# Input projection in eight k-chunks with the ada product woven into all but the first

## What was changed

The projection groups that went over two halves of k (eight groups over the lower, four over the upper, four more in stage B) become eight chunks j of four k-tiles. In each chunk eight groups of two slabs are computed; VectorE adds their four banks to sums in `PSUMS` (on-chip, in the place of x). x is read again from memory, chunk by chunk, into `HT`. Only the 32 ada slabs of chunk 0 come ahead of the projection; the other 224 are loaded by the ScalarE queue and woven in, one pair of slabs (a "quad" of 4 k-tiles) after each weight slab, somewhat denser at first. Stage B has whole `b_g` groups only. The S5 input matrix is scaled from 32-column factors in the last chunk, with 16 transposing matmuls, in place of 1064-column operations at the start; the GpSimd tables begin after the last chunk.

```diff
+def quads_after(n):
+    if n < 12:
+        return list(range(n + n // 3, n + n // 3 + (2 if n % 3 == 2 else 1)))
+    return [n + ADA_LEAD] if n + ADA_LEAD < 16 * (NJ - 1) else []      # NJ = 8, ADA_LEAD = 4
+def sum_at(j):
+    return 6 if j == 0 else 4
 # sync engine
-            with sp.Fori(1, 2 * ADA_1 * SPG // (2 * RING)) as r:
-                for n in range(2 * RING):
-                    sp.wait_ge(ada_used, r * 2 * RING + n + 1 - 2 * RING)
-                    sp.dma_start(ADA[:, n], a["ada"][r * 2 * RING + n]).then_inc(ada_landed[n], 16)
+            for n in range(2 * RING, 2 * SPG):
+                sp.wait_ge(ada_used, n + 1 - 2 * RING)
+                sp.dma_start(ADA[:, n % (2 * RING)], a["ada"][n]).then_inc(ada_landed[n % (2 * RING)], 16)
...
+            for n in range(SLAB_A - 2 * RING):
+                j, idx = divmod(n, SPC)                                 # SPC = 16
+                sp.wait_ge(w_lo_done, n + RING + 1)
+                sp.dma_start(RAW[:, n % RING], a["w"][n + 2 * RING]).then_inc(w_landed[n % RING], 16)
+                if idx == 2 and j < NJ - 1:
+                    sp.wait_ge(h_lo_done, j + 1 + 1)
+                    sp.dma_start(HT[:], a["x"][:, CK * (j + 1):CK * (j + 2), :]).then_inc(ht_in, 16)
 # TensorE
-            with pe.Fori(0, ADA_J - ADA_1) as jj:
-                for part in range(2):
-                    for c in range(SPH):
-                        for sl in (2 * c, 2 * c + 1):
-                            pe.wait_ge(adax_landed[sl % RING], 128 * jj + 64 * part + 16 * (sl // RING + 1))
-                            ada_slab(part, sl, ADAX[:, sl % RING])
-                        if c % 2 == 0:
-                            pe.wait_ge(h_lo_done, c // 2 + 1 + 1)
-                        slab((2 * jj + part) * SPH, c, KT // 2, 2 * jj + part, H_HI, H_LO, T)
-                    ada_sum(jj + ADA_1, part)
+            for j in range(NJ):
+                pe.wait_ge(h_lo_done, j + 1 + 1)
+                for c in range(SPC):
+                    g = c // 2
+                    slab(SPC * j, c, CK, N_P * j + g, H_HI, H_LO, T, k0=CK * j, c0=2 * g)
+                    if j < NJ - 1 and c == sum_at(j):
+                        ada_sum(j + 1, 0)
+                    if j < NJ - 1 and c == 12:
+                        ada_sum(j + 1, 1)
+                    for quad in quads_after(SPC * j + c):
+                        for m in (2 * quad, 2 * quad + 1):
+                            pe.wait_ge(adax_landed[m % RING], 16 * (m // RING + 1))
+                        ada_quad(quad % 16 // 8, quad % 8, (ADAX[2 * quad % RING], ADAX[(2 * quad + 1) % RING]))
+                    if j == NJ - 1 and c == 6:
+                        pe.wait_ge(lhs_ready, 1)
+                        pe.wait_ge(ms_in, 16 * 3)
+                        # 16 transposing matmuls of LHS against IDENT, then frfi_done
...
-            with pe.Fori(0, N_B // 2) as i:
-                for c in range(SPH):
-                    slab(SLAB_B + i * SPB, c, KT // 2, Q_B + 2 * i, H_HI, H_LO, T, k0=KT // 2)
+            with pe.Fori(0, N_B) as i:
                 for c in range(SPG):
-                    slab(SLAB_B + i * SPB + SPH, c, KT, Q_B + 2 * i + 1, H_HI, H_LO, T)
+                    slab(SLAB_B + i * SPG, c, KT, Q_B + i, H_HI, H_LO, T)
 # ScalarE
+            for j in range(NJ):
+                for c in range(AHEAD, AHEAD + SPC):
+                    hi(SPC * j, c)
+                    for quad in quads_after(SPC * j + c - RING) if SPC * j + c >= RING else ():
+                        for m in (2 * quad + RING, 2 * quad + RING + 1):
+                            if m < 2 * SPG * (ADA_J - 1):
+                                act.wait_ge(ada_used, 2 * SPG + m + 1 - RING)
+                                act.dma_start(ADAX[m % RING][:], a["ada"][2 * SPG + m]).then_inc(
+                                    adax_landed[m % RING], 16)
+                    if j < NJ - 1 and c == sum_at(j) + 3:
+                        acc_copy(j + 1, 0)
+                    if j < NJ - 1 and c == 15:
+                        acc_copy(j + 1, 1)
+                    if j < NJ - 1 and c == 17:
+                        h_hi(j + 1)
             tables(0, 0)
-            act.wait_ge(bank_free, 4 * (Q_U + N_U) + 4)
-            act.wait_ge(sg_cleared, 1)
+            act.wait_ge(bank_free, 4 * Q_A + 4)
+            act.wait_ge(sg_cleared, 2)
+            act.wait_ge(bb_ready, 1)
+            act.wait_ge(ms_in, 16 * 3)
 # VectorE
+            def gather(j, g):
+                q, nb_next = N_P * j + g, SPC * j + 2 * g + 2
+                if j == NJ - 1 and g < 4:
+                    dve.wait_ge(part_free, 1)
+                    if g:
+                        dve.wait_ge(part_out, 16 * g)
+                for b in range(BLK):
+                    bank_ready(q, b, nb_next)
+                    had, had_few = PSUMS[:, g, b, :], PSUMSS[:, g, b]
+                    if j == 0:
+                        nc.vector.tensor_copy(had, M[:, b, 0:T]).then_inc(bank_free, 1)
+                        continue
+                    if j < NJ - 1:
+                        tt(had, had, M[:, b, 0:T], ADD).then_inc(bank_free, 1)
+                        continue
+                    ... # last chunk: the sum goes to PART_B (spilled), CST or SG, in two adds
+            for j in range(NJ):
+                for c in range(AHEAD, AHEAD + SPC):
+                    lo(SPC * j, c)
+                    if c % 2 == 0:
+                        gather(j, (c - 4) // 2)
+                    if j < NJ - 1 and c == 11:
+                        h_tmp(j + 1)
+                    if j < NJ - 1 and c == 16:
+                        h_rows(j + 1)
+                    if j < NJ - 1 and c == 17:
+                        h_low(j + 1)
...
 # GpSimd
+            for n in range(4):
+                wait(bank_free, 4 * (N_P * (NJ - 1) + n) + 8)
+                pool.dma_start(part_b[n], PART_B[:]).then_inc(part_out, 16)
+            wait(part_out, 16 * 4)
+            wait(bank_free, 4 * Q_A + 4)
             nc.gpsimd.memset(SG[:, :, TP:SW:DS + 1], 0.0).then_inc(sg_cleared, 1)
+            nc.gpsimd.memset(CST[:, :, TP:SW:DS + 1], 0.0).then_inc(sg_cleared, 1)
             wait(bb_ready, 1)
+            wait(ms_in, 16 * 3)
             frac(0, 0)
             frac(1, 1)
```

More of the change, by code:

```diff
@@ L42 @@
 RING = 4
-SPH = SPG // 2
 SPGG = W_C // P // 2
-N_P, N_U, N_A, N_G, N_B, N_O = 8, 4, 8, 2, 8, 8
-SLAB_U = N_P * SPH
-SLAB_A = SLAB_U + N_U * SPH
+NJ, SPC = 8, 16
+CK = KT // NJ
+N_P, N_A, N_G, N_B, N_O = 8, 8, 2, 4, 8
+SLAB_A = NJ * SPC
 SLAB_G = SLAB_A + N_A * SPG
 SLAB_B = SLAB_G + N_G * SPGG
-SPB = SPH + SPG
-SLAB_O = SLAB_B + N_B // 2 * SPB
+SLAB_O = SLAB_B + N_B * SPG
 SLABS = SLAB_O + N_O * SPG
-Q_U = N_P
-Q_A = Q_U + N_U
+Q_A = NJ * N_P
 Q_G = Q_A + N_A
@@ L58 @@
 ADA_J = 8
-ADA_1 = ADA_J // 2
+ADA_LEAD = 4
 SW = TP + DB * (DS + 1)
@@ L71 @@
 NST = 32
-REP = 8 * P + NST + 8
+NTS = NST + 8
 TWO_PI = 6.283185307179586
@@ L154, in build @@
         MOD = at("mod", take(108), 3, BLK, 9)
-        MAGF = at("s5_mag_turn", take(80), 2, NST + 8)
+        MAGF = at("s5_mag_turn", take(80), 2, NTS)
+        FRFI = at("s5_fr_fi", take(80), 2, NTS)
         TURN = at("s5_turn", take(1), 1)
@@ L163, in build @@
         s = o
[L165 to L168, removed]
+        ADAX = [at(f"ada_ring_x{n}", off, 2, COLS) for n, off in enumerate(
+            (o_h + 28 * T, o_h + (KT + 28) * T, s + 4160, s + 5184))]
+        SQ = at("x_sq", o_h + 8 * T, 2, 4 * T)
+        SQA = at("x_sqa", o_h + 16 * T, 4 * T)
+        PSUMS = at("partial", o_act, N_P, BLK, T)
+        T0 = at("s5t", s, 14, NTS)
+        SPT = at("softplus_tmp", s + 14 * NTS, 4, 16)
         BB = at("s5_bb", s, 8, 2, P)
@@ L171, in build @@
         BBU_HI = at("s5_bb_unit_hi", s + 2304, 2, P, dt=F32R)
+        ACCS = at("ada_acc", s + 2048, COLS)
+        RSTD = at("rstd", s + 2560, T)
+        HT = at("h_tmp", s + 2880, BLK, T)
         MASK = at("s5_mask", s + 2560, SW)
         STEP = at("s5_step", s + 2888, SW)
[L174 to L180, removed]
+        LHS = at("s5_lhs", s + 3216, 2, 8, BLK, 32)
+        BT = at("s5_bt", s + 3216, 2, 4, P)
+        IDENT = at("ident", s + 5264, P)
+        PART_B = at("part_b", s + 5392, BLK, XW)
         COEF = at("s5_coef", s + 3216, SW)
@@ L309, in _ @@
             for n in range(RING):
[L310 to L322, removed]
-            for n in range(RING):
-                sp.wait_ge(ada_used, 2 * first - 2 * RING + n + 1)
-                sp.dma_start(ADAX[:, n], a["ada"][2 * first - RING + n]).then_inc(adax_landed[n], 16)
-            with sp.Fori(N_P * SPH // RING, SLAB_O // RING + 1) as r:
+                sp.dma_start(ADAX[n][:], a["ada"][first + n]).then_inc(adax_landed[n], 16)
+            for n in range(RING):
+                sp.wait_ge(w_lo_done, n + 1)
+                sp.dma_start(RAW[:, n], a["w"][RING + n]).then_inc(w_landed[n], 16)
+            for n in range(SLAB_A - 2 * RING):
```

(228 more changed lines are left out.)

170 lines of the change are left out of this document (43 added, 127 removed).

## What the kernel has to compute

```python
# 256 prompt + 64 sample tokens, D = 4096, all float32
mod = c @ w_ada + b_ada                       # 9 rows of c, w_ada 4096 x 12288
shift, scale, gate = jnp.split(mod, 3, axis=-1)
h = _rmsnorm(x, g_norm) * (1.0 + scale[:, None]) + shift[:, None]
proj = h @ w_in                               # w_in 4096 x 10240
a_b, a_c, a_x, a_g, b_x, b_g, c_u, c_g = _split_cols(proj)
# a: gated 3-tap conv;  b: 4-tap conv, gates, real recurrence (LRU), silu(b_g)
# c: complex recurrence (S5) over c_u, gelu, w_glu, silu(c_g)
mixed = jnp.concatenate([out_a, out_b, out_c], axis=-1) @ w_out
x = x + gate[:, None] * mixed                 # then a final rmsnorm
```

## The kernel as it stood

| What | Value |
|---|---|
| median of 3 runs | 2127.82 us |
| the profiled execution: own time / span | 2130.66 / 2129.1 us |
| TensorE (PE) busy | 1998.4 us, 94% |
| VectorE / ScalarE / GpSimd busy | 1050.7 / 799.5 / 433.9 us |
| three projection lines (L377 to L379) | 3584 matmuls each, 310 to 315 ns |
| mean granted TensorE clock | 0.982 |
| memory read / written | 463.09 / 10.07 MB |
| DMA queue 1 (all hardware queues' large loads) | 445.70 MB |

### Its profile

How to read it: one execution, slowest core, us unless ns; L and a number is a source line. 1 busy time by engine, 2 the same in 40 slices (tenths; PEclk the granted TensorE clock), 3 DMA queues, 4 the chain that set the end, 5 groups by cost and what they waited for, 6 DMA issues and landing times.

```text
span 2129.1 us, 36851 instructions
## 1 busy us (share of the span) xinstructions
PE 1998.4 (94%) x13066; PEld 1728.7 (81%) x13066; DVE 1050.7 (49%) x1324; ACT 799.5 (38%) x1075; POOL 433.9 (20%) x501
## 2 busy tenths in 40 slices
PE   2887999999999998999989999999999999999994
PEld 0111777778999997989989899999988899899893
DVE  3812233333447677666677555555653333333334
ACT  3001223233234444444435545547563223332232
POOL 0000000000107765867667100000000000000001
PEclk9999999999999999999999999999999999999997
DMA  7999999998544434334433444354557867777663
GB/s 310 410 410 379 339 335 350 348 328 293 183 138 129 136 117 132 129 112 132 140 112 125 171 147 165 129 182 131 171 196 262 294 249 282 261 267 287 246 237 138
DMA packets 129150, 473.89 MB, mean 223 GB/s; under 512 B 14640, under 2 KB 15472, under 8 KB 128960
## 3 DMA queue, kind: packets, MB, share of 16 engines
q1 hardware_dynamic: 122256, 445.70, 58.2%
q0 software_dynamic: 4816, 18.10, 2.5%
q10 hardware_dynamic: 2016, 9.42, 1.1%
HBM read 463.09 MB, written 10.07 MB: 222 GB/s over the span
## 4 chain that ended last, share of the span: by engine, by line
PE 74%; POOL 7%; DMA 7%; issue 5%; DVE 4%; ACTq 1%; ACT 1%; SPq 0%; POOLq 0%; DVEq 0%
PE m L377 22%; PE m L379 21%; PE m L378 21%; DMA ada_ring<-in_ada 6%; PE aux L395 4%; PE aux L502 3%; POOL s_tmpp L1263 1%; POOL s_tmpp L1260 1%; PE aux L483 1%; DVE x L1187 1%; POOL cos L1221 1%; POOL s_h__105 L1259 1%; POOL sin L1219 1%; DMA ada_ring_x<-in_ada 1%; DVE w_lo L836 1%
## 5 line engine op out<-in xcount | busy, mean ns | idle before, releaser
L377 PE MATMUL m<-h_hi,w_hi 128*128 128x320 f32 x3584 | 1129.0, 315 | 4.4 <-DVE w_lo L836 4.3
L379 PE MATMUL m<-h_hi,w_lo 128*128 128x320 f32 x3584 | 1109.9, 310 | 0.0
L378 PE MATMUL m<-h_lo,w_hi 128*128 128x320 f32 x3584 | 1109.6, 310 | 0.0
L836 DVE TENSOR_TENSOR w_lo<-w_raw,w_hi 128x1024 fp32r<-128x1024 f32 x456 | 576.7, 1278 | 825.6 <-ACT w_hi L531 824.2
L531 ACT ACTIVATE w_hi<-w_raw 128x1024 fp32r<-128x1024 f32 x456 | 478.1, 1056 | 875.7 <-PE m L379 575.7
L377 PEld LDWEIGHTS m<-h_hi,w_hi 128*128 128x128 f32 x3584 | 675.3, 188 | 104.0 <-issue 91.8
L378 PEld LDWEIGHTS m<-h_lo,w_hi 128*128 128x128 f32 x3584 | 675.9, 189 | 0.8
L379 PEld LDWEIGHTS m<-h_hi,w_lo 128*128 128x128 f32 x3584 | 675.2, 188 | 0.0
L395 PE MATMUL aux<-ada_ring,c_T 128*32 128x512 f32 x512 | 124.6, 633 | 25.0 <-DMA ada_ring<-in_ada 25.0
L395 PEld LDWEIGHTS aux<-ada_ring,c_T 128*32 128x32 f32 x512 | 17.7, 111 | 125.7 <-DMA ada_ring<-in_ada 122.3
L395 PE MATMUL aux<-ada_ring_x,c_T 128*32 128x512 f32 x512 | 70.3, 612 | 3.6 <-DMA ada_ring_x<-in_ada 3.6
(11 more groups left out here) (237 smaller groups left out, 1534.5 us busy)
## 6 DMA issues: line engine op xcount, KB each, us to landing
w_raw<-in_w SPq DMA_DIRECT2D x456, 512.0 KB, 4.4
ada_ring<-in_ada SPq DMA_DIRECT2D x128, 512.0 KB, 9.0
ada_ring_x<-in_ada SPq DMA_DIRECT2D x128, 512.0 KB, 6.0
gate_ring<-in_ada SPq DMA_DIRECT2D x128, 512.0 KB, 5.8
x<-in_x ACTq DMA_DIRECT2D x1, 5120.0 KB, 16.7
x<-in_x POOLq DMA_DIRECT2D x8, 640.0 KB, 5.0
out_y<-x SPq DMA_DIRECT2D x7, 640.0 KB, 3.0
part_b<-part_b POOLq DMA_DIRECT2D x4, 688.0 KB, 6.2
```

The source lines that it names most:

```text
L377: mm(out, w_hi, hi[:, k, :], start=k == k0, stop=False)
L378: mm(out, w_hi, lo[:, k, :], start=False, stop=False)
L379: last = mm(out, w_lo, hi[:, k, :], start=False, stop=k == k0 + nk - 1)
L836: tt(W_LO[:, c % RING], RAW[:, c % RING].rearrange("p (k n) -> p k n", k=2), W_HI[:, c % RING].bitcast(F32), SUB).then_inc(w_lo_done, 1)
```

## Expected

TensorE was taken as the bound: fed by ada slabs alone until about 209 us, full from the first projection matmul at 212.72. 2127.8 - 123 + 59 + 13 = 2077 us; stated 2079, range 2060 to 2103.

## On the chip

Change in run time: -1.4%.

The changed kernel takes 2100.05 us (median of 4 runs, 2095.64 to 2104.97) against 2128.6 us: ratio 0.9864, 95% interval 0.9839 to 0.9889. It is 28.5 us faster; 49 us were forecast. The profiled execution has a span of 2099.8 us at a mean granted clock of 0.972, before 2129.1 us at 0.982.

What follows compares the result with a forecast made beforehand.

Steps and rivals of the forecast that it cites:

- The earlier start: Ahead of the projection: no wait for 96 of 128 leading ada slabs; projection starts at about 90 instead of 213 us, minus 123.
- 48 more woven pairs: On TensorE in the projection: 48 added woven pairs of ada slabs at 1.23 us each, plus 59 us.
- I expect no transfer wait: Woven stretch: asks 330 GB/s for twice as long; 341 moved before without starving TensorE, 410 was reached; no wait.
- Given back at the S5 start: First S5 tiles: sine tables begin only after the last chunk's gathering, ScalarE waits for them; 6 to 8 us, not absorbed.
- Transposing products and gathers: Last chunk: small transposing products and gathers through one spill buffer cost about 5 us.
- The way to the other side: Two-slab groups: VectorE's splits and bank sums 1 us late in 64 groups, 64 us, ending at 2141; slower: chance 0.10.

## Review

### Why the prediction was right in its direction and too large in its size

The change made the kernel 28.5 us faster (2100.05 against 2128.6 us, ratio 0.9864, interval 0.9839 to 0.9889), inside the forecast range of 2060 to 2103 but 21 us above the forecast 2079. The main cause of the gain: 96 ada slabs that TensorE used to wait for ahead of the projection are now multiplied beside it. The projection starts at 81.4 us instead of 212.7, 131 us earlier, for 59 us of added woven pairs. The main cause of the missing 21 us: the woven ring has four slots and is reloaded through a second queue, so TensorE waits 15.7 us for it and runs at the lower clock behind several of the waits. Without the reloads the kernel took 2078.12 us, 21.9 less.

- **The earlier start, forecast as minus 123 us.** Measured 131.3 us. The last leading slab lands at 69.8 us, not 80 (TensorE's first product starts 6.5 us earlier, at the end of a wait of 31.0 us for VectorE's sums of x instead of 37.5; why, and the other 4 us, was not tested), and the steps up to the first matmul took 11.6 us (forecast 10). The forecast was right in kind and 8 us too small.
- **48 more woven pairs, plus 59 us.** The pace that this rests on was confirmed: with all reloads of woven ada slabs dropped there are 687 to 691 TensorE matmuls in each 100 us from 200 to 600 us; before it was 687 and 692 in the two from 300 to 500 us.
- **"I expect no transfer wait".** This is the step that failed. It compared rates: 330 GB/s wanted on average, 341 moved before without a wait, 410 reached. The rates were indeed there: with eight slots instead of four for the first 16 pairs, 370 GB/s flowed between 100 and 150 us, where the changed kernel moved 305. What was not worked out is the time from a slot's release to its next use. Beside the first 12 weight slabs lie 16 pairs, four for every three slabs, so behind every third slab two pairs follow each other; the second wants slots whose reload was issued one slab and one pair earlier, about 4.7 us (from 92.92 to 97.6 us in the trace), and two slabs take 7.0 us to land. That is a wait of 2.85 us, and the pair after it took 1.94 us instead of 1.07, at a clock of 0.68 in the mean of its 10 us. In the even part a slot is wanted again 8.3 us after its release, and the slowest loads took 9.6 us to land.
- **What the runs put in its place.** The changed kernel took 2100.05 us. With eight slots for those 16 pairs it took 2083.05 us, 17.0 less, and the waits fell from 15.7 to 4.0 us. With the reloads back on the sync engine's queue, still four slots, it took 2090.37 us, 9.7 less, with waits of 9.5 us; the slowest load of the even part then landed in 8.0 us. Both: 2076.23 us, waits 0.9 us (on another chip, where the kernel before took 2126.58 us). No reloads at all (shift and scale of seven chunks left out): 2078.12 us. The two remedies overlap (17.0 + 9.7 = 26.7, together 23.8), and with both, transfers cost nothing that the times can show. In the profiled executions the stretch from the first projection matmul to the first S5 product took 637.2 us in the changed kernel and 611.3 without reloads: 25.9 us, of which 15.7 are waits and 8.5 low clock.
- **Given back at the S5 start, forecast 6 to 8 us.** The forecast was that the first sine tables come late and ScalarE waits for them. It does: it stands idle for 6.36 us until GpSimd's table is there, and TensorE then waits 2.04 us at the first S5 product, where it did not wait before. The mechanism was right, the size about a third. TensorE's later waits for GpSimd's recurrence rose too, from 10.3 to 12.0 us; that the late start makes them was not shown.
- **Transposing products and gathers, forecast 5 us.** The 32 recorded products take 3.7 us and the waits for VectorE's gathers in the last chunk add up to 2.7 us (1.1, 0.7, 0.6 and 0.3): 6.4 together.
- **The way to the other side**, VectorE one microsecond late in 64 groups, did not come: those 2.7 us are all that TensorE waits for gathers, and its waits for weight splits grew by only 0.5 us.
- **Not in the sum.** From the first S5 product to the first load of the output stage the kernel after takes 827.9 us; before it took 933.6, and without its 32 extra slabs (113 us) 820.6. So 7 us are lost there. The longer waits for GpSimd (1.7 us), 2.4 us of new waits for ScalarE's bank copies in stage B and 0.5 us more for weight splits make 4.6 of them; the rest was not tested. Ahead of the first S5 product another 4 us or so were lost that were not traced.

That the total without transfer waits, 2078.12 us, is so near the forecast 2079 is partly luck: the start came 8 us earlier than forecast, and about as much was lost in the terms above. The forecast's own terms add up to 2077; the 2 us on top had no reason given.

### What to carry to other kernels

When loads are woven into matmuls, work out two things: the rate, and for the densest place the time from "slot released" to "slot wanted again" against the landing time of such a load under the traffic of that stretch. A ring that holds on average can fail where two uses stand together; a few extra slots there, in memory that is needed only later, were worth 17 us here. If urgent and patient loads share the DMA engines, putting the urgent one ahead in one queue was better here than a queue of its own (2090.37 against 2100.05 us, 2076.23 against 2083.05).

### What was not expected of the hardware

- Waits of 15.7 us cost 25.9 us in the profiled executions: after a pause of 2.85 us the granted clock was at the lower of its two levels, and the next eight matmuls took 1.94 us instead of 1.07. With the waits gone, the clock was 1.00 from 90 to 260 us. Not every pause did this: with one queue and four slots three of four pauses of 2.1 to 2.5 us left the clock at 1.00.
- A second hardware queue made the same loads land later (median 6.4 against 6.1 us) although they were issued at the same moment after the release (1.09 and 1.10 us). In the even part the slowest took 9.6 against 8.0 us, where 8.3 were to be had.
